# A hybrid mixer and mixture-of-experts layer on one core: six landing buffers for the expert weights in place of four

### What does this kernel compute?

```python
def clamped_swiglu(hid):
    x_glu = jnp.minimum(hid[..., ::2], SWIGLU_LIMIT)
    x_lin = jnp.clip(hid[..., 1::2], -SWIGLU_LIMIT, SWIGLU_LIMIT)
    return x_glu * jax.nn.sigmoid(SWIGLU_ALPHA * x_glu) * (x_lin + 1.0)

# moe_ffn, for each block of 128 rows xb with expert e:
    hid = xb @ w1[e] + b1[e]              # w1[e]: 1024 x 2048
    return clamped_swiglu(hid) @ w2[e] + b2[e]   # w2[e]: 1024 x 1024

# layer
    x = x + hybrid_mixer(rmsnorm(x, norm_mix), ...)
    x = x + moe_ffn(rmsnorm(x, norm_ffn), ...)
return rmsnorm(x, norm_final)
```

### What does the change do?

The expert stage loads into a list of six buffers, `landing`: the four of `raw`, and columns 2 to 5 of `t_hi` and of `t_lo`. The slots of `whi` and `wlo` stay four. From the first expert granule on, buffers go round by six, so a load waits for the low part of the granule six earlier. The first four expert granules wait as before; the fifth and sixth, which land in the new buffers, wait until TensorE has used all 60 granules of the mixer. Two semaphores are merged into others to make room for the two new ones. The diff, without its context lines where they say nothing:

```diff
--- before.py
+++ after.py
@@ -24,6 +24,7 @@
 BIG = 1e30
 
 RING = 4
+LANDING = 6
 GW = 2048
 MIX_GRANULES = 60
 STEPS = 4 * NE
@@ -82,6 +83,8 @@
         raw = sb("raw", [P, RING, GW])
         whi = sb("whi", [P, RING, GW], F32R)
         wlo = sb("wlo", [P, RING, GW], F32R)
+        with nc.sbuf_tensor("t_plain", [P, 2, KD, SEQ], F32) as t_plain:
+            pass
         t_hi = sb("t_hi", [P, KD, SEQ], F32R)
         t_lo = sb("t_lo", [P, KD, SEQ], F32R)
         with nc.sbuf_tensor("u_plain", [P, 8, SEQ], F32) as u_plain:
@@ -165,7 +168,9 @@
         y_d = dram("y_d", (SEQ * TOPK, D))
         bias_d = dram("bias_d", (NE, 3, 3072), BF16)
 
-        raw_in = [sem(f"raw_in{s}") for s in range(RING)]
+        raw_in = [sem(f"raw_in{s}") for s in range(LANDING)]
+        landing = ([raw[:, i] for i in range(RING)] +
+                   [t_plain[:, i, 2:6].rearrange("p a b -> p (a b)") for i in range(LANDING - RING)])
         hi_done, lo_done, granule_used = sem("hi_done"), sem("lo_done"), sem("granule_used")
         const_in, bias_raw_in, bias_split, bias_saved = (sem("const_in"), sem("bias_raw_in"),
                                                          sem("bias_split"), sem("bias_saved"))
@@ -187,8 +192,8 @@
         y_done, y_copied, y_saved = sem("y_done"), sem("y_copied"), sem("y_saved")
         comb_in = [sem(f"comb_in{i}") for i in range(8)]
         comb_used = sem("comb_used")
-        fin_in, out_ready, out_saved = (
-            sem("fin_in"), sem("out_ready"),
+        out_ready, out_saved = (
+            sem("out_ready"),
             sem("out_saved"))
         dve_own = sem("dve_own")
         one3_set, xg_clear, counts_out = sem("one3_set"), sem("xg_clear"), sem("counts_out")
@@ -272,8 +277,8 @@
         cols_in, cols_psum, cols_ready = sem("cols_in"), sem("cols_psum"), sem("cols_ready")
         xm_in, msq_done, mrms, xn_ready, ht_psum, ht_hi, ht_lo = (
             [sem("xm_in0"), sem("xm_in1")], sem("msq_done"), sem("mrms"), sem("xn_ready"), sem("ht_psum"), sem("ht_hi"), sem("ht_lo"))
-        buckets_in, table_rows_in, rel_psum, rel_copied, rel_saved, bias_in = (
-            sem("buckets_in"), sem("table_rows_in"), sem("rel_psum"), sem("rel_copied"), sem("rel_saved"),
+        buckets_in, rel_psum, rel_copied, rel_saved, bias_in = (
+            sem("buckets_in"), sem("rel_psum"), sem("rel_copied"), sem("rel_saved"),
             sem("bias_in"))
         dtw_in, dtw_hi, dtw_lo, dt_psum, dt_out = (sem("dtw_in"), sem("dtw_hi"), sem("dtw_lo"), sem("dt_psum"),
                                                    sem("dt_out"))
@@ -446,7 +451,7 @@
 
             load_panel(0)
             sp.wait_ge(buckets_in, 16)
-            sp.dma_start(hotb[0:NBK, 3 * BR:], rel_bias).then_inc(table_rows_in, 16)
+            sp.dma_start(hotb[0:NBK, 3 * BR:], rel_bias).then_inc(buckets_in, 16)
             sp.dma_start(bfull[:, 0:HID], b1[0]).then_inc(bias_raw_in, 16)
             sp.dma_start(bfull[:, HID:3072], b2[0]).then_inc(bias_raw_in, 16)
             load_panel(1)
@@ -540,33 +545,42 @@
 
             def __init__(self, first, passes=0, e=0):
                 assert PASS_GRANULES % RING == 0 and 12 % RING == 0
+                assert PASS_GRANULES % LANDING == 0 and 12 % LANDING == 0
                 self.slot = first % RING
                 self.n = first + passes * PASS_GRANULES + e * 12
                 if first < MIX_GRANULES:
+                    self.raw = first % RING
                     self.landed = landed_at[first]
+                    self.raw_before = self.n - RING if first >= RING else None
                 else:
-                    turn = first // RING + passes * (PASS_GRANULES // RING) + e * (12 // RING)
-                    self.landed = turn * 16 + 16 * extra[self.slot] + 16
+                    at = first - MIX_GRANULES
+                    self.raw = at % LANDING
+                    turn = at // LANDING + passes * (PASS_GRANULES // LANDING) + e * (12 // LANDING)
+                    self.landed = turn * 16 + (16 * n_slot[self.raw] if self.raw < RING else 0) + 16
+                    fresh = at < LANDING and isinstance(passes, int) and passes == 0 and isinstance(e, int) and e == 0
+                    self.raw_before = (self.n - LANDING if not fresh else self.n - RING if at < RING else None)
                 self.reused = first >= RING
 
         def split_hi(act, g):
 
-            act.wait_ge(raw_in[g.slot], g.landed)
+            act.wait_ge(raw_in[g.raw], g.landed)
             if g.reused:
                 act.wait_ge(granule_used, g.n - RING + 1)
-            nc.scalar.activation(whi[:, g.slot], raw[:, g.slot], ACT.Copy).then_inc(hi_done, 1)
+            nc.scalar.activation(whi[:, g.slot], landing[g.raw], ACT.Copy).then_inc(hi_done, 1)
 
         def split_lo(dve, g):
 
             dve.wait_ge(hi_done, g.n + 1)
-            nc.vector.tensor_tensor(wlo[:, g.slot], raw[:, g.slot], whi[:, g.slot].bitcast(F32),
+            nc.vector.tensor_tensor(wlo[:, g.slot], landing[g.raw], whi[:, g.slot].bitcast(F32),
                                     ALU.subtract).then_inc(lo_done, 1)
 
         def load(sp, g, src, shape):
-            if g.reused:
-                sp.wait_ge(lo_done, g.n - RING + 1)
-            dst = raw[:, g.slot].rearrange("p (k n) -> p k n", k=shape)
-            sp.dma_start(dst, src).then_inc(raw_in[g.slot], 16)
+            if g.raw_before is not None:
+                sp.wait_ge(lo_done, g.raw_before + 1)
+            else:
+                sp.wait_ge(granule_used, MIX_GRANULES)
+            dst = landing[g.raw].rearrange("p (k n) -> p k n", k=shape)
+            sp.dma_start(dst, src).then_inc(raw_in[g.raw], 16)
 
         def product(ps, a_hi, a_lo, b_hi, b_lo, start, stop):
 
@@ -1193,7 +1207,7 @@
                         m.then_inc(ht_psum, 1)
 
             def table_rows():
-                pe.wait_ge(table_rows_in, 16)
+                pe.wait_ge(buckets_in, 32)
                 for g in range(NG):
                     nc.tensor.matmul(bank[0:HPG, 5 + g, 0:BR], hotb[:, 3 * BR + HPG * g:3 * BR + HPG * g + HPG],
                                      hotb[:, BR * g:BR * g + BR], start=True, stop=True).then_inc(rel_psum, 1)
@@ -1569,7 +1583,7 @@
 
             over_passes(sp, run)
             sp.wait_ge(h2_ready, TT)
-            sp.dma_start(wfin, norm_final.unsqueeze(0).broadcast_to([P, D])).then_inc(fin_in, 16)
+            sp.dma_start(wfin, norm_final.unsqueeze(0).broadcast_to([P, D])).then_inc(norm_in, 16)
             for t in range(TT):
                 sp.wait_ge(out_ready, t + 1)
                 sp.dma_start(out_rows[:, t], resid[:, t]).then_inc(out_saved, 16)
@@ -1912,7 +1926,7 @@
             nc.vector.tensor_scalar(ss2, ss2, 1.0 / D, EPS, ALU.mult, ALU.add).then_inc(rms_ready, 1)
             dve.wait_ge(rms_ready, 4)
             link(nc.vector.reciprocal(rstd2, rstd2))
-            dve.wait_ge(fin_in, 16)
+            dve.wait_ge(norm_in, 32)
             for t in range(TT):
                 nc.vector.scalar_tensor_tensor(out=resid[:, t], in0=resid[:, t], scalar=rstd2[:, t:t + 1],
                                                in1=wfin, op0=ALU.mult, op1=ALU.mult).then_inc(out_ready, 1)
```

### What did one profiled run look like?

How to read it: one execution, slowest core, us unless ns; L and a number is a source line. 1 busy time by engine, 2 the same in 40 slices (tenths; PEclk the granted TensorE clock), 3 DMA queues, 4 the chain that set the end, 5 groups by cost and what they waited for, 6 DMA issues and landing times.

```text
span 2183.0 us, 27151 instructions
## 1 busy us (share of the span) xinstructions
PE 2064.9 (95%) x9469; PEld 1650.1 (76%) x9564; DVE 1563.9 (72%) x1481; ACT 1270.6 (58%) x1312; POOL 316.5 (15%) x215
## 2 busy tenths in 40 slices
PE   6999999999999999879999999999999999999991
PEld 5888887777777788767777777777777777777771
DVE  5233335466766645359898999989999999999985
ACT  4334343355555542327777777777777777777761
POOL 0000000030320200001121212121212121212113
PEclk9999999899999999879999999999999999999995
DMA  7222222212220472429999999999999999999985
GB/s 233 86 78 69 75 94 92 98 58 83 72 78 29 149 265 97 147 94 355 361 359 353 357 359 359 357 355 344 360 369 351 357 349 367 361 363 367 361 312 198
DMA packets 236969, 522.45 MB, mean 239 GB/s; under 512 B 16663, under 2 KB 28239, under 8 KB 236848
## 3 DMA queue, kind: packets, MB, share of 16 engines
q1 hardware_dynamic: 222864, 489.60, 63.1%
q0 software_dynamic: 12944, 29.38, 3.6%
q10 hardware_dynamic: 1104, 2.69, 0.4%
HBM read 508.41 MB, written 30.51 MB: 247 GB/s over the span
## 4 chain that ended last, share of the span: by engine, by line
PE 66%; DVE 10%; DMA 10%; issue 8%; ACT 5%; POOL 1%; another core or an unknown queue 0%; SPq 0%; DVEq 0%; POOLq 0%; ACTq 0%
PE bank L573 19%; PE bank L575 18%; PE bank L574 18%; DMA raw<-in_w_dram 8%; DVE wlo L562 5%; ACT whi L557 3%; DVE arena L1035 1%; PE bank L1336 1%; PE bank L1475 1%; PE bank L1448 1%; PE bank L1995 1%; PE bank L1969 1%; PE bank L1305 1%; PE bank L1322 1%; POOL raw L1630 1%
## 5 line engine op out<-in xcount | busy, mean ns | idle before, releaser
L562 DVE TENSOR_TENSOR wlo<-raw,whi 128x2048 fp32r<-128x2048 f32 x444 | 1015.8, 2295 | 230.1 <-ACT whi L557 226.4
L557 ACT ACTIVATE whi<-raw 128x2048 fp32r<-128x2048 f32 x444 | 848.7, 1915 | 210.6 <-DMA raw<-in_w_dram 101.9
L573 PE MATMUL bank<-whi,t_hi 128*128 128x512 f32 x1312 | 530.0, 404 | 16.3 <-DVE t_lo L1866 11.6
L575 PE MATMUL bank<-whi,t_lo 128*128 128x512 f32 x1312 | 513.2, 391 | 0.0
L574 PE MATMUL bank<-wlo,t_hi 128*128 128x512 f32 x1312 | 513.0, 391 | 0.0
L573 PEld LDWEIGHTS bank<-whi,t_hi 128*128 128x128 f32 x1312 | 255.2, 195 | 80.3 <-issue 28.1
L575 PEld LDWEIGHTS bank<-whi,t_lo 128*128 128x128 f32 x1312 | 255.0, 194 | 50.6
L574 PEld LDWEIGHTS bank<-wlo,t_hi 128*128 128x128 f32 x1312 | 255.4, 195 | 47.3 <-issue 1.0
L573 PE MATMUL bank<-t_hi,whi 128*128 128x512 f32 x608 | 245.7, 404 | 2.7 <-DVE t_lo L941 2.3
L575 PE MATMUL bank<-t_hi,wlo 128*128 128x512 f32 x608 | 239.7, 394 | 0.0
L574 PE MATMUL bank<-t_lo,whi 128*128 128x512 f32 x608 | 239.4, 394 | 0.0
(11 more groups left out here) (266 smaller groups left out, 2082.5 us busy)
## 6 DMA issues: line engine op xcount, KB each, us to landing
raw<-in_w_dram SPq DMA_DIRECT2D x384, 1024.0 KB, 7.1
raw<-in_w_in_dram SPq DMA_DIRECT2D x42, 1024.0 KB, 5.1
raw<-in_w_branch_ssm_dram SPq DMA_DIRECT2D x8, 1024.0 KB, 12.6
raw<-in_w_in_dram SPq DMA_DIRECT2D x8, 512.0 KB, 5.3
yt_d<-arena SPq DMA_DIRECT2D x16, 256.0 KB, 2.2
arena<-yt_d SPq DMA_DIRECT2D x4, 1024.0 KB, 9.8
arena<-gate_d SPq DMA_DIRECT2D x2, 2048.0 KB, 10.2
raw<-in_w_out_dram SPq DMA_DIRECT2D x4, 1024.0 KB, 5.2
```

Source lines behind the costliest of these rows:

```text
L557: nc.scalar.activation(whi[:, g.slot], raw[:, g.slot], ACT.Copy).then_inc(hi_done, 1)
L562: nc.vector.tensor_tensor(wlo[:, g.slot], raw[:, g.slot], whi[:, g.slot].bitcast(F32), ALU.subtract).then_inc(lo_done, 1)
L573: nc.tensor.matmul(ps, a_hi, b_hi, start=start, stop=False)
L575: return nc.tensor.matmul(ps, a_lo, b_hi, start=False, stop=stop)
```

### What were the times without the change?

| | before |
|---|---|
| time, median of 3 runs | 2181.18 us (2177.5 to 2185.24) |
| profiled execution: time, span | 2184.79 us, 2183.0 us |
| mean granted TensorE clock | 0.973 |
| PE busy | 2064.9 us (95%) |
| DVE busy | 1563.9 us (72%) |
| ACT busy | 1270.6 us (58%) |
| DMA | 522.45 MB, mean 239 GB/s |
| loads of expert weights | 384 of 1024 KB |

### Did it help?

The edit saved 0.63% of the run time.

| | before | after |
|---|---|---|
| time, median of 8 runs | 2182.70 us (2176.57 to 2189.81) | 2171.01 us (2167.39 to 2174.06) |
| ratio, 95% interval | 1 | 0.9937 (0.9921 to 0.9953) |
| span of the profiled execution | 2183.0 us | 2165.5 us |

The change makes the kernel faster by 0.63%, 13.8 us by the ratio (10.3 to 17.2 us). Three lines of after answer to the earlier trace rows: length of the stretch, busy us of each engine, granted clock, DMA share, GB/s.

A forecast was written before the change was run, and what follows sets the result against it. The prediction took TensorE and the DMA stream as almost level limits of the expert stage. Head start 5.8 us plus fewer uneven-demand stalls 2 us made 7.8 us: 2181.2 - 7.8 = 2173.4 us, predicted as 2173.5, range 2163 to 2181 us.

The forecast's parts named there:

- Two limits almost level: Expert stage, about 955 to 2140 us: TensorE busy 887.7 of 900 us, DMA at 359 GB/s and share 0.99.
- The head start of two granules: Expert loads run two granules further ahead while the router works, queues nearly idle; 2 x 2.9 = 5.8 us gained.
- Evening out: Within an expert, stalls from uneven demand shrink as the ring holds six granules, not four; 2 us, stream rate unchanged.
- At most 17.8 us are to be had: Expert stage: TensorE's free time, 12.3 us between 1200 and 2100 us plus 5.5 us between 960 and 1200.
- The way to slower: Extra loads delay the normed-row store, first gather, later gathers and scatters; 2 us per wait, 2189 us; chance of slower 0.10.
- The way to little gain: Expert stage: TensorE is the true limit, the head start melts within a few experts; 2179 us; chance of within 0.3% 0.34.

### Why was the prediction right in its range and wrong in its sizes?

The cause of the gain is the depth of the ring through all 32 experts. The kernel took 2171.0 us in place of 2182.7, ratio 0.9937. With the first ten expert loads held back so that there is no head start, the ratio is still 0.9948 (0.9928 to 0.9968); with all six buffers in place and every load waiting for the granule four earlier, as in a ring of four, it is 0.9994 (0.9976 to 1.0011). TensorE needs 36.2 us for an expert. With a third of the expert matmuls taken out, so that TensorE no longer sets the pace, a ring of four brings an expert's weights in 36.15 us on average, between 33.2 and 38.6 us, and a ring of six in 34.25 us. So four buffers gave a stream just as fast as TensorE, and its slow periods stopped TensorE: 13.0 us over the stage in the profiled executions. TensorE's waits there fell from 11.5 to 0.6 us, and one of them, of 2.0 us, had another 1.6 us of slower matmuls behind it. Six buffers can bring the weights 2 us per expert faster than needed. By an estimate from the traces, a ring of four goes round in 12.1 us at TensorE's pace, of which landing takes 7.1 us and the two splits 4.2 us, so a granule could be 0.8 us late before the ring fell behind TensorE; in a ring of six it is some 7 us.

- *Two limits almost level*: right. It was read from TensorE's 888 of 900 us, 359 GB/s, and ScalarE's waits on either side (75.7 us for weights, 51.3 us for TensorE). The pace that remains is TensorE's 36.2 us per expert.
- *The head start of two granules gives 5.8 us, all of it at the end, as far as the stream is the limit*: mis-sized, and not the main part. With six buffers for the first ten expert loads only and the distance of four from then on, the ratio was 0.9981 (0.9965 to 0.9998), 4.2 us. With the deep ring behind it, the head start adds almost nothing in the stage: 1119.8 us from first to last expert without it, 1119.2 us with it. What isn't limited by the stream can't keep a lead of the stream.
- *Evening out is worth 2 us, since the queues have only about 1% to give; the rate of the stream doesn't rise*: this is the step that failed. The ring without the head start gave 11.4 us (7.0 to 15.7), where 2 was forecast. Even by its own premise 2 us was too little, as 1% of the 1132 us from first to last expert is 11 us, and in the changed kernel the rate did rise by less than 1%, from 359 to 361 GB/s. The premise was wrong as well. The 1% was read from the DMA share of 0.99. With a third of the expert matmuls taken out, that share is 1.00 at 362 GB/s with four buffers and 1.02 at 382 GB/s with six, so it says that the engines have packets, and not that they can't move more. The Trainium skill warns of this (Perfetto Trace Analysis, Identifying the Most-Contended Engine): for DMA it uses HBM utilization and not the occupancy, as 16 engines make occupancy misleading. The pair at 362 and 382 GB/s agrees. The Trainium skill's HBM Reference (Specifications (TRN2)) puts a core's share at about 358 GB/s when both cores of a pair stream, and more when one streams alone; the 382 GB/s of this one core agree.
- *At most 17.8 us are to be had, TensorE's idle time between 960 and 2100 us*: held, with 13.0 us gained in the stage, but it wasn't a true bound. It was too high, as some 90 matmul records are missing in that stretch of the trace and leave gaps: the waits named there make only 11.5 us. And it left out that TensorE counts as busy while its matmuls run at the lower clock after a wait; so one wait of 2.0 us cost 3.6 us.
- *The way to slower, by loads that hold up gathers and scatters*: didn't occur. A gather landed in 8.6 us after the change (8.3 before), a scatter in 9.3 (9.3 before), and from the second expert on no wait for them shows on TensorE. The contention is there, but the other way round: with the gathers' bytes taken away the kernel with four buffers ran at a ratio of 0.9965 (0.9952 to 0.9977), and its loads landed in 6.0 us in place of 7.1.
- *The way to little gain, TensorE as the true limit*: half right. TensorE is the limit, and so a head start melts; but the losses that a short ring lets through are worth more than the head start.

The sum was 7.8 us where 13.8 were measured; the range held it. That is in part luck: two sizes were wrong in opposite ways, the head start too high and the evening out too low. The profiles alone would have misled as well: their difference is 17.5 us, of which 4.6 lie in the router stage. There the 64 router matmuls took 10.9 us before and 8.3 us after, at granted clocks of 0.64 and 0.86, and among the other kernels this stage ended anywhere between 953.8 and 958.9 us, late for two of those that load early (957.2 and 957.6). So nothing ties that part to the change; it looks like spread between executions.

### What carries over to other kernels?

When two limits look level in a profile, ask what each could do alone: take a third of the other's work away and read the period. A DMA share of 1.00 doesn't show a full stream; compare its rate and its landing times with more loads in flight. And a ring that just keeps pace on average loses time at each slow spell, since the engine behind it can't catch up (no period before was under 36.22 us), so depth pays through the whole stage and not only at its start.

### What did the runs show of the hardware?

- With the DMA share at 1.00 or above, all traffic, most of it loads of 1 MB, came to 362 GB/s with four buffers (7.2 us from issue to landing) and to 382 GB/s with six (11.5 to 12.3 us).
- After a gap of 1.99 us TensorE's next eight matmuls started 0.43 us apart and then again 0.23 us apart, with a granted clock of 0.73 and 0.70 in the two stretches of 3 us: part of the time at 1.2 and part at 2.4 GHz. The loss was 3.6 us in all.
- The same 64 small matmuls of the router took 8.3 to 11.0 us in different executions; 8.3 us went with a granted clock of 0.86 there, 10.9 us with 0.64.
